# A streaming encoder layer on eight cores: 36 of 68 normalised token tiles turned by a transposing DMA

## The edit

The tiles in `NDMA` (FFN 1: 8 to 16; both memory tiles; mixer: 0 to 3; attention: 8, 9, 10 and 12 to 16; FFN 2: 0 to 3 and 8 to 16) are turned by `dma_start_transpose`, issued by SyncE once VectorE has scaled the tile; it writes the feature-major tile directly. TensorE's transposes and ScalarE's copy of these tiles go. A scaling whose buffer was read by such a DMA waits for that DMA to land, and readers of the turned tiles wait for both kinds.

```diff
+        NDMA = {NBF1 + t for t in range(8, NT)} | {NBMEM, NBMEM + 1} | {NBMIX + t for t in range(4)}
+        NDMA |= {NBATT + t for t in (8, 9, 10, 12, 13, 14, 15, 16)} | {NBF2 + t for t in (0, 1, 2, 3)}
+        NDMA |= {NBF2 + t for t in range(8, NT)}
+        def by_pe(n):
+            return n - len([m for m in NDMA if m < n])
+        def by_dma(n, par):
+            return 16 * len([m for m in NDMA if m < n and m % 2 == par])
+        def norms_done(w, n):
+            w.wait_ge(s_xTc, by_pe(n))
+            for par in range(2):
+                if by_dma(n, par) > 0:
+                    w.wait_ge(l_nt[par], by_dma(n, par))
+        def xnb_free(w, n):
+            if n >= 2:
+                if n - 2 in NDMA:
+                    w.wait_ge(l_nt[n % 2], by_dma(n - 1, n % 2))
+                else:
+                    w.wait_ge(s_xT, by_pe(n - 1))
...
         def sp(e):
+            def norm_turn(n, dst, rows=128):
+                w.wait_ge(s_xn, n + 1)
+                e.dma_start_transpose(out=dst, in_=xnb[n % 2][0:rows, :]).then_inc(l_nt[n % 2], 16)
+            def f_turn(p, t):
+                b = [b for b in range(5) if t in FT[b]][0]
+                lo = (t - FT[b][0]) * 128
+                norm_turn((NBF1, NBF2)[p] + t, ffn_mem[p][0][b][:, :, lo:lo + rows_of(t)], rows_of(t))
+            for t in range(8, 12):
+                f_turn(0, t)
             w.wait_ge(l_wd[1], 16)
             e.dma_start(out=memt[:], ...)
...
+            for t in range(12, NT):
+                f_turn(0, t)
             gain(NBMEM, n_mem)
+            for mt in range(2):
+                norm_turn(NBMEM + mt, mnT[:, :, mt * 128:(mt + 1) * 128])
             gain(NBMIX, n_mix)
...   (in the loop that stores the blocks of x1d)
+                if b < 2:
+                    w.wait_ge(s_pu, U[26])
+                    for t in (2 * b, 2 * b + 1):
+                        norm_turn(NBMIX + t, xgC[0][:, :, t * 128:(t + 1) * 128])
...   (after x2_load(2))
+            w.wait_ge(s_grp, made("aq", 7))
+            for t in (8, 9, 10):
+                norm_turn(NBATT + t, xgA[0][:, :, (t - 8) * 128:(t - 7) * 128])
+            w.wait_ge(s_grp, made("aq", 15))
+            for t in range(12, 16):
+                norm_turn(NBATT + t, xgA[1][:, :, (t - 12) * 128:(t - 11) * 128])
+            norm_turn(NBATT + 16, xgAS[:], 64)
             gain(NBF2, n_ffn2)
+            w.wait_ge(s_sc, 24)
+            for t in range(4):
+                f_turn(1, t)
+            w.wait_ge(s_sc, 34)
+            w.wait_ge(s_pv, 34)
+            for t in range(8, NT):
+                f_turn(1, t)
             gain(NBFIN, n_final)
...   (TensorE's norm_T and ScalarE's norm_copy)
+                if n in NDMA:
+                    return
...   (VectorE's scaling)
-                w.wait_ge(s_xT, n - 1)
+                xnb_free(w, n)
```

More of the change, by code:

```diff
@@ L263, in build_nc @@
         t_cvo = sem("t_cvo"); t_x2 = sem("t_x2"); t_S = sem("t_S"); t_y = [sem(f"t_y{i}") for i in range(4)]
+        l_nt = [sem("l_nt0"), sem("l_nt1")]
         s_sq = sem("s_sq"); s_mh = sem("s_mh"); s_ms = sem("s_ms"); s_rs = sem("s_rs")
@@ L401, in xg_store @@
             def xg_store(b):
-                w.wait_ge(s_xTc, NBMIX + 4 * b + 4)
+                norms_done(w, NBMIX + 4 * b + 4)
                 e.dma_start(out=xnd[b], in_=xgC[b % 2][:]).then_inc(t_xg[b % 2], 16)
@@ L723, in norm_T @@
             def norm_T(n, rows=128):
+                if n in NDMA:
+                    return
                 w.wait_ge(s_idb, 1)
                 w.wait_ge(s_xn, n + 1)
-                w.wait_ge(s_xTc, n)
+                w.wait_ge(s_xTc, by_pe(n))
                 for k in range(KC):
@@ L732, in kv_step @@
             def kv_step(s):
-                w.wait_ge(s_xTc, NBMIX)
+                norms_done(w, NBMIX)
                 w.wait_ge(s_kve, s)
@@ L758, in gate_up @@
                     k_w = 16 * (3 * p + gi // 2 + 1)
-                    w.wait_ge(s_xTc, nb + FT[b][-1] + 1)
+                    norms_done(w, nb + FT[b][-1] + 1)
                     for fi in range(2 if p == 0 and i == 0 else 0, gf):
@@ L810, in start_up @@
                             norm_T(NBF1 + t)
-                        w.wait_ge(s_xTc, 2 * h + 2)
+                        norms_done(w, 2 * h + 2)
                         for fi in range(2):
@@ L860, in pairs @@
                 xg = xgC[b % 2] if b < 4 else xgS
-                w.wait_ge(s_xTc, NBMIX + min(NT, 4 * b + 4))
+                norms_done(w, NBMIX + min(NT, 4 * b + 4))
                 w.wait_ge(l_winc, 32)
@@ L987, in h_head @@
                 else:
-                    w.wait_ge(s_xTc, NBMIX + NT)
+                    norms_done(w, NBMIX + NT)
                     for hh in range(4):
@@ L1049, in h_yT @@
                 w.wait_ge(s_hTc, u)
-                w.wait_ge(s_xTc, norms)
+                w.wait_ge(s_xTc, by_pe(norms))
                 for h in range(4):
@@ L1075, in attn_q @@
                 w.wait_ge(l_wq, 16)
-                w.wait_ge(s_xTc, NBATT + min(NT, 4 * b + 4))
+                norms_done(w, NBATT + min(NT, 4 * b + 4))
                 for k in range(KC):
@@ L1279, in norm_copy @@
             def norm_copy(n, dst, rows=128):
-                w.wait_ge(s_xT, n + 1)
+                if n in NDMA:
+                    return
+                w.wait_ge(s_xT, by_pe(n + 1))
                 e.copy(out=dst, in_=BF[:, 0:1024].rearrange("p (k t) -> p k t", k=KC)[:, :, 0:rows]).then_inc(s_xTc, 1)
```

## The computation

```python
D_MODEL, SEQ, DEC_SEQ, D_FF, N_MEM = 1024, 2048, 32, 2816, 256

def rms_norm(x, g):
    xf = x.astype(jnp.float32)
    y = xf * lax.rsqrt(jnp.mean(xf * xf, axis=-1, keepdims=True) + EPS)
    return (y * g.astype(jnp.float32)).astype(x.dtype)

def swiglu(x, w_gate, w_up, w_down):
    return (jax.nn.silu(x @ w_gate) * (x @ w_up)) @ w_down

def encoder_layer(x, conv_buf, s0, mk, mv, lb, w):
    x = x + 0.5 * swiglu(rms_norm(x, w['ffn1_norm']), ...)
    z = rms_norm(x, w['mix_norm']) @ w['w_in']
    c_val, c_gate, hq, hf, hi, hg = jnp.split(z, SPLITS, axis=-1)
    y_conv, new_buf = conv_group(c_val, c_gate, conv_buf, ...)
    y_hgrn, new_s = hgrn_group(hq, hf, hi, hg, s0, lb, w['hgrn_norm'])
    x = x + jnp.concatenate([y_conv, y_hgrn], axis=-1) @ w['w_out']
    x = x + mem_attend(rms_norm(x, w['xattn_norm']), mk, mv, w['xattn_wq'], w['xattn_wo'])
    x = x + 0.5 * swiglu(rms_norm(x, w['ffn2_norm']), ...)
    return x, new_buf, new_s
# the memory keys and values come from rms_norm(mem, g) @ wk, @ wv; a last rms_norm gives y
```

## The kernel as it stood

| | before |
|---|---|
| median of 3 runs | 1614.13 us |
| the profiled execution, its own time | 1614.98 us |
| its span on the slowest core (8 cores: 1602.4 to 1613.4) | 1613.4 us |
| TensorE matmul busy | 1512.4 us (94%) |
| VectorE, ScalarE, GpSimd busy | 827.3, 542.7, 191.5 us |
| chain that ended last: TensorE, VectorE, ScalarE, DMA | 84%, 5%, 3%, 2% |
| of it the turning transposes, `ps_tT L728` | 2% |
| hardware queue (SyncE) | 74.93 MB, 13.5% of 16 engines |
| software queue (GpSimd) | 52.58 MB, 22.1% of 16 engines |

### Its profile

One profiled execution on the slowest core, in us unless ns is written; L12 is line 12 of the kernel. 1 busy time (PEld: TensorE's weight loads), 2 busy tenths in 40 slices (PEclk: granted clock), 3 DMA queues, 4 the chain that ended last, 5 costly groups with the idle time before them and its releaser, 6 DMA issues.

```text
span 1613.4 us, 26718 instructions; the slowest of 8 cores (1602.4 to 1613.4 us)
## 1 busy us (share of the span) xinstructions
PE 1512.4 (94%) x9288; PEld 801.5 (50%) x9428; DVE 827.3 (51%) x1277; ACT 542.7 (34%) x1068; POOL 191.5 (12%) x309
## 2 busy tenths in 40 slices
PE   4899999999999989889999989988999999999996
PEld 3454454544554556654445445554454545444543
DVE  2453433454446654546667556674543434544457
ACT  3431111111112342467767556463421111111133
POOL 2221000000000221211111121012210000000012
PEclk9899999999999999989999989999999999999998
DMA  9946024326142586264223340054031100540014
GB/s 184 201 78 98 14 48 84 54 51 105 27 66 105 152 161 171 56 122 123 105 105 145 135 127 1 14 80 72 8 61 32 26 14 1 79 79 1 1 53 164
DMA packets 81875, 129.22 MB, mean 80 GB/s; under 512 B 15675, under 2 KB 53435, under 8 KB 80721
## 3 DMA queue, kind: packets, MB, share of 16 engines
q0 software_dynamic: 47248, 52.58, 22.1%
q1 hardware_dynamic: 34497, 74.93, 13.5%
HBM read 143.84 MB, written 34.00 MB: 110 GB/s over the span
## 4 chain that ended last, share of the span: by engine, by line
PE 84%; DVE 5%; issue 4%; ACT 3%; DMA 2%; SPq 1%; POOL 1%; DVEq 0%; POOLq 0%; ACTq 0%
PE ps_ta L768 10%; PE ps_td L780 9%; PE ps_tb L768 9%; PE ps_tc L780 9%; PE ps_tg L801 6%; PE ps_tf L801 6%; PE ps_te L801 6%; PE ps_tT L728 2%; DMA sb_xres<-x_in 2%; PE ps_ta L975 1%; PE ps_tc L1078 1%; PE ps_tc L1188 1%; PE ps_tb L1078 1%; PE ps_tc L985 1%; PE ps_tb L985 1%
## 5 line engine op out<-in xcount | busy, mean ns | idle before, releaser
L1330 ACT ACTIVATE sb_sg_f<-ps_ta 128x512 f32<-128x512 f32 (+2 forms) x110 | 57.4, 522 | 400.1 <-PE ps_ta L768 396.6
L1670 DVE TENSOR_TENSOR sb_hT_f<-sb_sg_f,ps_tc 128x512 bf16<-128x512 f32 (+2 forms) x110 | 65.4, 594 | 238.7 <-PE ps_tc L780 216.3
L1670 DVE TENSOR_TENSOR sb_hT_f<-sb_sg_f,ps_td 128x512 bf16<-128x512 f32 (+2 forms) x110 | 65.3, 594 | 223.9 <-PE ps_td L780 222.8
L768 PE MATMUL ps_ta<-sb_xnT_f,sb_wg_f 128*128 128x512 bf16 (+2 forms) x856 | 172.1, 342 | 5.5 <-ACT sb_xnT_f L1281 3.0
L780 PE MATMUL ps_td<-sb_xnT_f,sb_wu_f 128*128 128x512 bf16 (+2 forms) x859 | 173.9, 343 | 0.7
L780 PE MATMUL ps_tc<-sb_xnT_f,sb_wu_f 128*128 128x512 bf16 (+2 forms) x865 | 173.1, 342 | 0.7 <-DVE sb_hT_f L1670 0.4
L768 PE MATMUL ps_tb<-sb_xnT_f,sb_wg_f 128*128 128x512 bf16 (+2 forms) x857 | 172.4, 341 | 0.8
L1330 ACT ACTIVATE sb_sg_f<-ps_tb 128x512 f32<-128x512 f32 (+2 forms) x110 | 57.4, 522 | 219.4 <-PE ps_tb L768 216.2
L801 PE MATMUL ps_tg<-sb_wd_f,sb_hT_f 128*128 128x512 bf16 (+1 forms) x485 | 126.9, 379 | 3.0 <-DVE sb_xres L1710 2.1
L801 PE MATMUL ps_tf<-sb_wd_f,sb_hT_f 128*128 128x512 bf16 (+1 forms) x489 | 127.8, 379 | 1.4 <-DVE sb_xres L1710 0.3
L801 PE MATMUL ps_te<-sb_wd_f,sb_hT_f 128*128 128x512 bf16 (+1 forms) x488 | 127.6, 379 | 1.6 <-DVE sb_xres L1710 0.6
(11 more groups left out here) (301 smaller groups left out, 2003.5 us busy)
## 6 DMA issues: line engine op xcount, KB each, us to landing
sb_xres<-x1d SPq DMA_DIRECT2D x16, 512.0 KB, 3.2
y_out<-sb_yb SPq DMA_DIRECT2D x16, 512.0 KB, 2.7
x2d<-sb_xres SPq DMA_DIRECT2D x14, 512.0 KB, 2.6
x1d<-sb_xres SPq DMA_DIRECT2D x3, 2048.0 KB, 6.6
sb_xres<-x2d SPq DMA_DIRECT2D x3, 2048.0 KB, 9.3
sb_wd_f<-w1d POOLq DMA_DIRECT2D x5, 1024.0 KB, 11.3
sb_wd_f<-w2d POOLq DMA_DIRECT2D x5, 1024.0 KB, 8.3
sb_xres<-x_in SPq DMA_DIRECT2D x8, 512.0 KB, 10.4
```

What stands on the lines that cost most here:

```text
L768: mm = e.matmul(pg[u % 2][:, 0:n], lhsT=wgs[s][:, k, fi * 128:(fi + 1) * 128], rhs=xnT[b][:, k, :], start=(k == 0), stop=(k == KC - 1))
L1330: e.activation(out=sg[u % 2][:, 0:n], in_=pg[u % 2][:, 0:n], func=AF.Silu).then_inc(s_sg, 1)
L1670: e.tensor_tensor(out=hT[i % 2][:, fi, 0:n], in0=sg[u % 2][:, 0:n], in1=pu[u % 2][:, 0:n], op=ALU.mult).then_inc(s_h, 1)
```

## On the chip

Slower: a run takes 0.66% more time than it did.

The kernel takes 1626.94 us (median) against 1614.13 us before: ratio 1.0066, 95% interval 1.0052 to 1.0080. It is slower by about 0.7%, where 1604 us was forecast. Disturbed executions, such as the one of 1701.87 us here, count in the medians but not in the ratios, so a ratio can differ a little from the quotient of two medians. The profiled execution took 1621.2 us, the shortest of the five; its numbers show where the time went, a few microseconds short of the median.

What follows compares the result with a forecast made beforehand. The prediction took TensorE, busy 94% of the span, to bound the kernel: 1614 us, less 14 us of freed TensorE time, plus 4 us of VectorE waits, gives 1604 us, 8 times in 10 between 1593 and 1624 us.

Steps and rivals of the forecast that it cites:

- What bounds the kernel, and the gain: Whole kernel: TensorE, busy 94% of the span, bounds it; 36 tiles at 0.44 us are 15.8 us, about 14 us gained.
- The landing time: At the tiles turned by DMA: a 256 KB tile was estimated to land in 4 to 8 us.
- The waiting that the buffers hide: Third tile of a block: VectorE waits 1 to 5 us, mostly hidden by double buffers; 4 us taken off the gain.
- The way to the other side: Five FFN blocks: landing after 10 us or more stalls TensorE some 6 us each; about 1630 us; chance of slower 0.26.

## Review

### Why the prediction was wrong

**The main cause.** Slower, 1626.94 against 1614.13 us, because four of the 36 tiles, tiles 8 to 11 of FFN 1, are turned by DMA while GpSimd's queue loads 3 MB of weights. Beside those loads the first three of them landed 14.4, 21.8 and 8.6 us after their issue; in a quiet stretch a turned tile landed in 3.0 us. With only these four tiles put back on TensorE the kernel took 1610.63 us; with only these four turned by DMA it took 1633.49 us against 1615.34 us; and with them turned by DMA but the weight loads held back until they had landed (FFN 1's tiles 12 to 16 on TensorE), 1602.88 us.

**What bounds the kernel, and the gain: right.** The forecast said that TensorE bounds the kernel and that each turned tile frees it for 0.44 us, of which some 14 us in all would be gained. The five stages without a stall gained 13.9 us in the profile, and the kernel with 27 tiles turned, none of them in FFN 1, gained 10.4 us, 0.38 us a tile.

**The landing time: the step that failed.** The forecast took 4 to 8 us for 256 KB, from plain loads of 512 and 1024 KB. It measured 14.4, 21.8 and 8.6 us at tiles 8 to 10. The turned tiles travel as packets of about 250 bytes, 1056 to a full tile. Without weight loads they were quicker than forecast (3.0 us at tiles 12 to 14, 3.9 us in the median in the mixer), but beside the weight queue each queue passed one packet for one of the other, 1336 against 1343 in 11 us, and that rate, not the bytes, set how long a tile took to pass. One of the loads read for the estimate had taken 10.3 us beside weight traffic; it should have been asked first which of the tiles fall into such a stretch. The weight loads, issued just before, ended only at 82 us in the trace before, and tile 8 is scaled at 59 us.

**The waiting that the buffers hide: mis-sized with it.** VectorE was to wait 1 to 5 us at the third tile of a block, mostly hidden, for 4 us in all. At tiles 8 to 11 of FFN 1 it waited 12.3 us at the third and 7.3 us at the fourth tile. Being in order, it held back two hidden products and the residual adds; TensorE filled its three down-projection banks and stood for 15.4 us. Then the granted clock was 0.50 for a stretch, the 1.2 GHz level, in which three groups of matmuls took 5.05 us instead of 2.6. Together 17.9 us at this one block, against 4 forecast for the whole kernel.

**The way to the other side: right in kind, wrong in where.** As its strongest rival the forecast named a landing of 10 us or more, VectorE holding back products and adds, and TensorE stalling 6 us in each of five blocks, for 1630 us. The chain is the one that was seen. That its time was near is partly luck, for it came from one stall of 15.4 us and a second of 4.8 us, at tile 16 beside the 2 MB load of `wkv`, and not from five of 6 us. Tiles 12 to 14, in a quiet stretch, landed in 3.0 us and made VectorE wait 0.37 us. FFN 2 gained 4.9 us, and the tiles turned ahead of it show that a slow landing need not cost: the first two met weight loads as well and landed in 11.4 and 9.8 us, yet from 1060 to 1190 us VectorE waited 2.8 us for turned tiles and TensorE not at all. Putting tiles 12 to 16 of FFN 1 back as well as 8 to 11 brought 5.7 us more (1610.63 to 1604.95 us).

**What stays open.** The packets passed one for one explain some 9 us of a tile's landing. Why tile 8's first packets came only some 5 us after its issue, and tile 16's some 4 us after, against 1.1 us in a quiet stretch, isn't shown; at tile 8 the last load of `x` was still ahead in the queue. No run held the weights back with all tiles of FFN 1 on TensorE, so what that order alone is worth isn't known.

### What to carry to other kernels

Before work is moved from a compute engine to a DMA, ask of each place what else is in the DMA engines then, and count packets as well as bytes: here nine tiles in FFN 1 cost more than the other 27 gained (1626.94 us with them, 1604.95 without, 1615.34 before). Where the place is worth it, order the transfers: the weights, held back to 71.5 us, were first needed at 125 us, and one wait ahead of their issue, with the other five tiles of FFN 1 on TensorE, turned a loss of 0.7% into a gain of 0.8%. A buffer that is freed by a DMA makes its in-order writer inherit the DMA's worst landing time, so look at what else that writer feeds.

### What the runs showed of the hardware that was not expected

- A 128x1024 bf16 tile turned by DMA landed in 3.0 to 3.9 us (medians by stage) when the weight queue was idle, about as long as a plain load of 512 KB (3.4 us for `x1d`). The Trainium skill, "VectorE: DVE Perf Modes", section "The three transpose paths", gives 1309 ns for one 128x128 block by DMA; eight times that, an estimate, would be 10.5 us, and the trace's 3.0 us for eight blocks in one DMA shows that it doesn't multiply.
- Beside weight loads the same transfer landed after 8.6 to 21.8 us. Where both queues had work, they passed packets one for one (1343 and 1336 in 11 us), so the queue with 0.25 KB packets moved 0.33 MB while the other moved 1.75 MB.
- The first packets of a turned tile moved 1.1 us after its issue in a quiet stretch, and 4 to 5 us after it beside weight loads (tiles 12, 16 and 8 of FFN 1).
- A stall of 15.4 us cost TensorE 2.5 us more behind it, at half clock.
